# Attention with two heads per job: paired row halves for scores, paired column halves for values, scales folded into the queries

### Which function is being tuned?

```python
    def with_prev(t):
        tb = t.reshape(B, nb, W, ATTN_KV_HEADS, ATTN_HEAD_DIM)
        prev = jnp.concatenate([jnp.zeros_like(tb[:, :1]), tb[:, :-1]], axis=1)
        return jnp.concatenate([prev, tb], axis=2)

    kc, vc = with_prev(k), with_prev(v)
    scale = ATTN_HEAD_DIM ** -0.5
    s = jnp.einsum('bnqkgd,bnskd->bnkgqs', qb, kc,
                   preferred_element_type=jnp.float32) * scale
    qpos = jnp.arange(W)[:, None] + W
    kpos = jnp.arange(2 * W)[None, :]
    dist = qpos - kpos
    blk = jnp.arange(nb)[:, None, None]
    valid = (dist >= 0) & (dist < WINDOW) & (blk * W + kpos - W >= 0)
    slopes = alibi_slopes().reshape(ATTN_KV_HEADS, ATTN_GROUP)
    s = s - slopes[:, :, None, None] * dist.astype(jnp.float32)
    s = jnp.where(valid[None, :, None, None], s, MASK_VALUE)
    sink = jnp.broadcast_to(sinks.astype(jnp.float32).reshape(ATTN_KV_HEADS, ATTN_GROUP)[:, :, None, None],
                            s.shape[:-1] + (1,))
    p = jax.nn.softmax(jnp.concatenate([s, sink], axis=-1), axis=-1)[..., :-1]
    o = jnp.einsum('bnkgqs,bnskd->bnqkgd', p.astype(v.dtype), vc)
    return o.reshape(B, S, ATTN_WIDTH)
```

```python
scale = (MLA_NOPE_DIM + MLA_ROPE_DIM) ** -0.5
...
s = (jnp.einsum('bqhd,bkhd->bhqk', qn, k_nope)
     + jnp.einsum('bqhd,bkd->bhqk', qr, k_rot)).astype(jnp.float32) * scale
p = masked_softmax(s, key_idx[None, :] <= tc[:, None])
return jnp.einsum('bhqk,bkhd->bqhd', p.astype(v.dtype), v)
```

### Which lines change?

Each job now does two heads (`pairs`). The scores of the two heads are issued one behind the other, then the two bias matmuls; where heads are 64 wide, the first head lies in rows 0 to 63 of the array and the second in rows 64 to 127, and each writes a PSUM bank of its own. The 96-wide heads of the latent attention are paired as well, but both start at row 0. The values are multiplied for each query tile as soon as its copies are there, the two heads in turns, each in one half of the columns; one matmul then has 128 moving columns instead of up to 512. The scales go into the queries as they are evicted, so that the reduction can write the negated maximum at once and the separate scaling of the maximum falls away; the sum with the sink, the reciprocal and the gate run once for two heads. The bias with positions is multiplied by an identity times 0.125.

```diff
+    def a_scaled(dst, by):
+        return lambda bank, chain: nc.scalar.activation(dst, bank, ACT.Copy, scale=by)
...
-    def attention_stage(name, jobs, units, chunks=NT, turns=0, first=None, ahead=None):
-        n = len(jobs)
-        NS, NPB, NPT = 4, 4, 2
+    def attention_stage(name, pairs, units, chunks=NT, turns=0, sinks=None, ahead=None):
+        n = len(pairs)
+        NB, RPB, RPT = 2, 3, 3
         score_banks = (0, 1, 2, 7)
+        score = lambda j: ps[:, score_banks[j % 4]]
+        last_pair = [max(p for p, x in enumerate(pairs) if x["unit"] == u) for u in range(len(units))]
+        first_pair = [min(p for p, x in enumerate(pairs) if x["unit"] == u) for u in range(len(units))]
+        width = max(x["n"] for x in pairs)
         with ExitStack() as st:
-            prob = sb(st, name + "_prob", [P, NPB, max(j["n"] for j in jobs)])
-            ptT = sb(st, name + "_ptT", [P, 2, chunks, T])
-            mx = sb(st, name + "_mx", [P, 4, 4])
-            rs = sb(st, name + "_rs", [P, 4, 4])
-            names = ["scores", "negmax", "expd", "prob", "turned", "copied", "pv", "unit_out", "dve", "sinkexp"]
-            scores_ready, negmax_ready, exp_ready, prob_ready, turned, copied, pv_done, unit_out, dve, sinkexp = sems(
+            prob = sb(st, name + "_prob", [P, RPB, 2, width])
+            ptT = sb(st, name + "_ptT", [P, RPT, 2, chunks, P])
+            mx = sb(st, name + "_mx", [P, 4, 2])
+            less_sinks = sb(st, name + "_less", [P, HEADS])
+            eighth = sb(st, name + "_eighth", [P, P], BF16)
+            rs = sb(st, name + "_rs", [P, 4, 3, 2])
+            names = ["scores", "negmax", "expd", "prob", "turned", "copied", "pv", "unit_out", "dve", "eighth_made"]
+            scores_ready, negmax_ready, exp_ready, prob_ready, turned, copied, pv_done, unit_out, dve, eighth_made = sems(
                 st, " ".join(f"{name}_{x}" for x in names))
             block = st.enter_context(nc.Block())
-            groups = sorted({j["group"] for j in jobs})
-            last_job = {g: max(i for i, j in enumerate(jobs) if j["group"] == g) for g in groups}
-            unit_of = {g: u for u, un in enumerate(units) for g in un["groups"]}
-            side = {1 + (x * n) // turns for x in range(turns)}
+            side = [1 + (x * n) // turns for x in range(turns)]
...
+                def scores(p):
+                    x = pairs[p]
+                    if p >= NB:
+                        pe.wait_ge(exp_ready, 2 * (p - NB) + 2)
+                    for h in range(2):
+                        l, r = x["scores"][h]
+                        nc.tensor.matmul(score(2 * p + h)[:, 0:x["n"]], l, r, start=True, stop=False, skip_group_check=True)
+                    for h in range(2):
+                        r, a = x["bias"][h]
+                        nc.tensor.matmul(score(2 * p + h)[:, a:x["n"]], identb if x["sink"] is None else eighth[:], r, start=False, stop=True,
+                                         skip_group_check=True).then_inc(scores_ready, 1)
+
+                def turn(p):
+                    x = pairs[p]
+                    for h in range(2):
+                        j = 2 * p + h
+                        pe.wait_ge(prob_ready, j + 1)
+                        if j >= 2:
+                            pe.wait_ge(copied, j - 1)
+                        for c in range(x["n"] // P):
+                            mm = nc.tensor.transpose(ps[:, 3 + h, c * P:(c + 1) * P], prob[:, p % RPB, h, c * P:(c + 1) * P], ident)
+                        mm.then_inc(turned, 1)
+
+                def values(p):
+                    x = pairs[p]
+                    u = x["unit"]
+                    if u >= 2 and p == first_pair[u]:
+                    pe.wait_ge(copied, 2 * p + 2)
+                    for both in zip(x["pv"](0, bank, ptT[:, p % RPT, 0]), x["pv"](1, bank, ptT[:, p % RPT, 1])):
+                        for lhsT, rhs, out, start, stop in both:
+                            mm = nc.tensor.matmul(out, lhsT, rhs, start=start, stop=stop, skip_group_check=True)
+                if sinks is not None:
+                    pe.wait_ge(eighth_made, 1)
+                for p in range(n + 3):
+                    if p < n:
+                        scores(p)
+                    if 2 <= p < n + 2:
+                        turn(p - 2)
+                    if p >= 3:
+                        values(p - 3)
...
+                def maxima(p):
+                    x = pairs[p]
+                    m = mx[:, p % 4]
+                    for h in range(2):
+                        v.wait_ge(scores_ready, 2 * p + h + 1)
+                        if p >= 4 and h == 0:
+                            v.wait_ge(exp_ready, 2 * (p - 4) + 2)
+                        ins = nc.vector.tensor_reduce(m[:, h:h + 1], score(2 * p + h)[:, 0:x["n"]], AX.X, ALU.max, negate=True)
+                    if x["sink"] is not None:
+                        chain(ins)
+                        ins = nc.vector.tensor_tensor(m, m, less_sinks[:, x["sink"]::4], ALU.min)
+                    ins.then_inc(negmax_ready, 1)
+                def finish(p):
+                    x = pairs[p]
+                    r = rs[:, p % 4]
+                    v.wait_ge(exp_ready, 2 * p + 2)
+                    if x["sink"] is not None:
+                        chain(nc.vector.tensor_tensor(r[:, 0], r[:, 0], r[:, 1], ALU.add))
+                    chain(nc.vector.reciprocal(r[:, 2], r[:, 0]))
+                    if x["gate"] is not None:
+                        chain(nc.vector.tensor_tensor(r[:, 2], r[:, 2], x["gate"], ALU.mult))
+                    for h in range(2):
+                        pr = prob[:, p % RPB, h, 0:x["n"]]
+                        nc.vector.tensor_scalar(pr, pr, r[:, 2, h:h + 1], None, ALU.mult).then_inc(prob_ready, 1)
+                if sinks is not None:
+                    nc.vector.tensor_scalar(eighth[:], identb, 0.125, None, ALU.mult).then_inc(eighth_made, 1)
+                    tile, *loaded = sinks
+                    v.wait_ge(*loaded)
+                    chain(nc.vector.tensor_scalar(less_sinks[:], tile[:], -1.0, None, ALU.mult))
+                for p in range(n + 4):
+                    if p < n:
+                        maxima(p)
+                    if 1 <= p <= n:
+                        finish(p - 1)
+                    for x in range(side.count(p)):
+                    if done < len(units) and last_pair[done] <= p - 4:
+                        v.wait_ge(pv_done, last_pair[done] + 1)
+                        units[done](ps[:, 5 + done % 2], chain).then_inc(unit_out, 1)
...
+                def exps(p):
+                    x = pairs[p]
+                    r = rs[:, p % 4]
+                    act.wait_ge(negmax_ready, p + 1)
+                    if p >= RPB:
+                        act.wait_ge(turned, 2 * (p - RPB) + 2)
+                    if p >= 4:
+                        act.wait_ge(prob_ready, 2 * (p - 4) + 2)
+                    for h in range(2):
+                        less = mx[:, p % 4, h:h + 1]
+                        ins = nc.scalar.activation(prob[:, p % RPB, h, 0:x["n"]], score(2 * p + h)[:, 0:x["n"]], ACT.Exp,
+                                                   bias=less, accum_out=r[:, 0, h:h + 1])
+                        if x["sink"] is not None:
+                            head = x["sink"] + 4 * h
+                            ins = nc.scalar.activation(r[:, 1, h:h + 1], sinks[0][:, head:head + 1], ACT.Exp, bias=less)
+                def copy(p):
+                    c = pairs[p]["n"] // P
+                    if p >= RPT:
+                        act.wait_ge(pv_done, p - RPT + 1)
+                    for h in range(2):
+                        act.wait_ge(turned, 2 * p + h + 1)
+                        nc.scalar.activation(ptT[:, p % RPT, h, 0:c], ps[:, 3 + h, 0:c * P].rearrange("p (c q) -> p c q", c=c),
+                                             ACT.Copy).then_inc(copied, 1)
+                if sinks is not None:
+                    act.wait_ge(*sinks[1:])
+                for p in range(n + 2):
+                    if p < n:
+                        exps(p)
+                    if p >= 2:
+                        copy(p - 2)
+                    if ahead is not None and p in (n // 2, n // 2 + 1):
+                        ahead.make_hi(act, p - n // 2)
...
-    specs += [use("T", "act", a_copy(qT[:, i])) for i in range(2)]
+    specs += [use("T", "act", a_scaled(qT[:, i], 0.125)) for i in range(2)]
...
+        pairs, units = [], []
+        def window_pv(b):
+            def f(half, bank, pt):
+                tiles = range(max(b - 1, 0), b + 1)
+                return [(vt[:, kt, 64 * half:64 * half + 64], pt[:, c], bank[rows, b * P:(b + 1) * P], c == 0, kt == b)
+                        for c, kt in enumerate(tiles)]
+            return f
...
+            for b in range(NT):
+                k0 = max(b - 1, 0) * P
+                nk = (b + 1) * P - k0
```

(139 more changed lines are left out.)

8 lines of the change are left out of this document (removed).

### Where does the old version spend its time?

How to read it: one execution, slowest core, us unless ns; L and a number is a source line. 1 busy time by engine, 2 the same in 40 slices (tenths; PEclk the granted TensorE clock), 3 DMA queues, 4 the chain that set the end, 5 groups by cost and what they waited for, 6 DMA issues and landing times. The chain is left out here.

```text
span 2367.7 us, 24354 instructions
## 1 busy us (share of the span) xinstructions
PE 2040.2 (86%) x8002; PEld 1359.9 (57%) x8002; DVE 1585.8 (67%) x3456; ACT 477.7 (20%) x1073; POOL 828.9 (35%) x633
## 2 busy tenths in 40 slices
PE   5998779959798989989998889888866579999987
PEld 4875568748537966555655555555522257734455
DVE  4568745568999966666666666666777875346664
ACT  3344122122212320000000000000000132334551
POOL 3420034433110025665555455544566422300002
PEclk8997589979899989999999999999988789989998
DMA  7986879667473669999999999999999622100002
GB/s 285 356 307 214 274 287 390 232 256 260 167 292 122 217 262 396 402 402 402 402 402 403 404 402 402 402 403 404 402 401 401 253 95 85 54 36 1 1 1 71
DMA packets 203900, 648.09 MB, mean 274 GB/s; under 512 B 19840, under 2 KB 52736, under 8 KB 202496
## 3 DMA queue, kind: packets, MB, share of 16 engines
q1 hardware_dynamic: 118384, 335.60, 37.9%
q0 software_dynamic: 73728, 268.47, 28.8%
q10 hardware_dynamic: 11664, 42.47, 5.2%
HBM read 560.48 MB, written 85.98 MB: 273 GB/s over the span
## 5 line engine op out<-in xcount | busy, mean ns | idle before, releaser
L1643 PE MATMUL ps<-arena 128*128 128x512 f32 x1024 | 509.9, 645 | 150.3 <-DVE arena L1500 101.0
L1511 DVE CUSTOM_DVE_ANT_0 arena<-arena 128x1024 bf16<-128x1024 f32 x256 | 313.3, 1225 | 247.7 <-DMA arena<-u_rows,u_row 132.4
L1632 PE MATMUL ps<-rows_n,arena 128*128 128x256 f32 x2048 | 464.7, 379 | 0.0
L1632 PEld LDWEIGHTS ps<-rows_n,arena 128*128 128x128 f32 x2048 | 386.9, 190 | 95.7 <-issue 49.7
L1643 PEld LDWEIGHTS ps<-arena 128*128 128x128 f32 x1024 | 204.4, 206 | 400.9 <-issue 263.5
L1375 POOL DMA_INDIRECT arena<-u_rows,u_row x256 | 284.8, 1113 | 313.1 <-DMA gates<-arena 168.4
L1375 POOL DMA_INDIRECT arena<-in_v,expert x192 | 207.1, 1078 | 324.3 <-DVE arena L1532 297.2
L1532 DVE SCALAR_TENSOR_TENSOR arena<-arena,wt 128x1024 f32<-128x1024 f32 x192 | 246.2, 1283 | 0.5
L192 DVE STREAM_TRANSPOSE tdst<-tsrc 128x1024 f32<-128x1024 f32 x128 | 155.4, 1230 | 85.5 <-DMA u_rows<-tdst 41.0
L1609 ACT ACTIVATE ge<-dots 128x2 f32<-128x2 f32 x128 | 26.0, 203 | 909.7 <-DVE dots L1511 909.7
L237 POOL TENSOR_TENSOR in_wlo<-in_raw,in_whi 128x1024 fp32r<-128x1024 f32 x45 | 114.1, 2538 | 234.5 <-ACT in_whi L233 234.5
(11 more groups left out here) (409 smaller groups left out, 2936.4 us busy)
## 6 DMA issues: line engine op xcount, KB each, us to landing
tsrc<-in_u SPq DMA_DIRECT2D x128, 512.0 KB, 7.8
u_rows<-tdst SPq DMA_DIRECT2D x128, 512.0 KB, 6.2
arena<-in_u SPq DMA_DIRECT2D x128, 512.0 KB, 10.7
arena<-in_v SPq DMA_DIRECT2D x128, 512.0 KB, 12.1
in_raw<-in_panels ACTq DMA_DIRECT2D x37, 512.0 KB, 4.2
gates<-arena SPq DMA_DIRECT2D x8, 2048.0 KB, 8.8
arena<-gates SPq DMA_DIRECT2D x32, 512.0 KB, 18.7
mg_raw<-in_panels ACTq DMA_DIRECT2D x28, 512.0 KB, 6.8
```

The source lines that it names most:

```text
L1511: nc.vector.tensor_tensor_reduce(out=junk[:, n % 2], in0=u_slot[n % NU], in1=hrows[:, n // NPICK], scale=1.0, scalar=0.0, op0=ALU.mult, op ...
L1632: mm = nc.tensor.matmul(ps[:, j % 2, 0:TD], ud[:, j % RJ, k], rows_n2[:, 0, k], start=k == 0, stop=k == KD - 1)
L1643: mm = nc.tensor.matmul(ps[:, 4 + 2 * t + c], park[:, j % NPK, t * P:(t + 1) * P], vd[:, j % RJ, c * T:(c + 1) * T], start=j == 0, stop=j ...
```

### How long did it take before?

| | us |
|---|---|
| median of three runs | 2369.66 (2368.72 to 2372.24) |
| span of the profiled execution | 2367.7 |
| PE busy | 2040.2 (86%) |
| DVE busy | 1585.8 (67%) |
| ACT busy | 477.7 (20%) |
| POOL busy | 828.9 (35%) |
| first to last touch of the "wa" probabilities | 165.1 to 231.6 |
| first to last touch of the "ca" probabilities | 2117.1 to 2299.9 |

### What was expected?

The prediction took TensorE to bound the second attention stage, the first being less clear. It summed 38 us less in the second and 8 less in the first to 46 us, giving 2324 us, range 2298 to 2352.

### What happened to the run time?

Run time went down by 2.3%.

The changed kernel takes 2313.07 us (median of four runs, 2308.53 to 2313.46), beside 2369.19 us for the kernel before in the same measurement: ratio 0.9766, 95% interval 0.9749 to 0.9784, or 56 us less. It is faster.

The account below looks back on a forecast made before the run.

Parts of the forecast that it names:

- TensorE bounds the second stage: Second attention stage: TensorE was taken as the bound, busy for 181.15 of 188 us, VectorE for 127.37, ScalarE for 97.83.
- Of the four instructions of a score pair only the middle two overlap, 10 us: Second stage, scores of 64-wide heads: in-order issue lets a quarter of 16 x 2.6 us overlap, about 10 us saved.
- The values save 25 us: Second stage, value products in turns: nearly half of 24 x 2.30 us goes, less some exposed weight loads: 25 us.
- VectorE ends near 100 us and should not become the bound: Second stage: VectorE loses 96 scalings, 14.7 us, and half its reciprocals and gates, ending near 100 us, not the bound.
- The first stage gains 8 us: First attention stage: 8 us less, since both of its busy engines, TensorE and VectorE, lose work.
- The rival: Value products: column halves do not overlap, 128-column products expose loads, adding 39 us, about 2405 us; slower had 0.06.

### Why was the prediction right in sign and range, and where its steps failed?

The forecast was 2324 us with a range of 2298 to 2352, from 38 us less in the second attention stage and 8 less in the first. Measured were 2313.07 us after 2369.19. The sign and the range hold; the second stage came out near the forecast (39.8 us less, 185.8 to 146.0), partly by errors that cancel: the scores were priced too low, VectorE's part and the granted clock at nothing. The first stage gave 18.4 us, so its forecast was less than half. The agreement of the total is in part luck.

**The main cause.** Two heads share TensorE's array at the same time. The scores of two 64-wide heads, one on rows 0 to 63 and one on rows 64 to 127, take 1.07 us against 512 keys, where one head took 1.05; the values of two heads, each on half of the columns and in turns, take 2.78 us for four query tiles, where one took 2.30. With both overlaps undone and all else of the change kept, the kernel took 2374.16 us, 0.2% above the kernel before. With the scores alone apart (each head's bias product right behind its scores) it took 2344.40 us, with the values alone apart (one head's products after the other's) 2321.55 us.

The granted clock differed between these kernels, so the size is read where it was 1.00. Two 64-wide heads in both branches took 30.42 us before and 22.31 after, 26.18 with the scores apart, 24.40 with the values apart and 29.04 with both apart. So 6.7 of the 8.1 us gained are the two overlaps, and 1.4 us stay with the rest of the change. That the median with both apart shows nothing of this rest goes with a lower clock: 0.88 in the second stage and 0.50 in the first, against 0.94 and 0.72 before.

**"TensorE bounds the second stage"** was right: 179.74 of 185.8 us busy. Taking 96 scalings off VectorE in the kernel before changed that stage by 1.4 us only.

**"Of the four instructions of a score pair only the middle two overlap, 10 us"** was the step that failed most plainly. I took it that the second head could start only when both instructions of the first had begun. The trace has two in flight from the start and the other two from 0.54 us on, so the pair is as short as one head. In the trace the four query tiles of a pair take 2.97 us (0.42, 0.63, 0.85 and 1.07), and those of one head took 2.93 before (0.41, 0.63, 0.84 and 1.05; my estimate was 2.6); eight pair groups save 8 x (2 x 2.93 - 2.97), about 23 us of TensorE's work, not 10. The Trainium skill, "TensorEngine Tiling (Array Packing)", Key Properties, says that different tiles can execute loads and matmuls in parallel; the pair's 1.07 us agrees. The 96-wide heads, which start at the same row, show the contrast: 1.82 us for two, where one took 0.86. The pair's 1.07 us is also less than twice that 0.86, so it is an overlap and not only a shorter way from one product to the next.

**"The values save 25 us"** was near: 12 x (2 x 2.30 - 2.78) is 22 us of TensorE's work. The compressed branch's products, which had no term, overlapped too and give another 4 us (1.00 us for two heads, where it was 1.00 for one, in each of four units). With the 23 us of the scores this makes 49 of the 52 us by which TensorE's busy time fell. In time the value overlap was worth 8.5 us undone alone, and 30 us undone after the scores (2344.40 to 2374.16), of which 7.7 us are one stretch that fell to half clock.

**"VectorE ends near 100 us and should not become the bound"** held as it was said: VectorE is busy for 97.08 of 146 us. What failed is the price of its shorter work, which I put at nothing in the second stage. With the small instructions put back to one set for each head and the overlaps kept, the kernel took 2341.06 us, 28 us more, 15.8 of it in the second stage. They stand between a pair's scores and its turn, so a pair's way through the three engines gets longer though VectorE has time to spare: the exponentials waited 71.3 us for the maxima in place of 55.2. The 15.8 us are not all of this kind. Pieces of equal work at full clock in both kernels were 0.2 to 1.1 us longer, about 8 us in all by my estimate, and the rest lies where the clock was lower (0.89 over the stage in place of 0.94). With the overlaps undone as well, the same instructions cost 0.2 us of the stage, but 3.5 us in the pieces at full clock. That they cost more behind a relieved TensorE is likely; by how much, the runs leave open.

TensorE's work fell by 52 us and the stage by 39.8, so 12 us more of it are idle. TensorE now waits 17.1 us for ScalarE's copies of the turned blocks, and its loads 14.5 us for VectorE's normalised probabilities. The Trainium skill, "TensorEngine Tiling (Array Packing)", PSUM Bottleneck, warns that a faster TensorE can leave the copying out of PSUM as the bottleneck; the 17.1 us, 0.2 before, agree, with VectorE's share beside them.

**"The first stage gains 8 us"** was less than half of the 18.4 measured. Two things had no price. VectorE was a limit there of the same size as TensorE (58.69 and 57.59 of 66.5 us): folding the scales alone, on the kernel before, gave 5.0 us at an unchanged clock of 0.72. And the granted clock moved: 0.72 before, 0.82 after, 0.58 with the small instructions per head, where the stage lost 13.2 us, and 0.51 with the scores apart, where TensorE was busy for 63.24 of 65.6 us and the stage lost 17.5 us. How the 13.2 and the 17.5 us divide between the work and the clock no run separates.

**The granted clock in the second stage** had no term, and it hides what the parts gave. All of the stage's gain seems to lie in the part with 64-wide heads (129.4 to 85.5 us, 43.9 less), while from the first latent scores on the stage takes 60.5 us and took 56.4. But before, two stretches of the 64-wide part at clocks of 0.54 and 0.67 took 13.94 and 14.85 us, where the same work at 1.00 took 8.00 and 8.43, which is 12 of the 43.9 us; after, two stretches at 0.85 and 0.88 lost some 3 us in this way. The latent part ran at 1.00 throughout before and at 0.92 after. At 1.00 two latent heads take 12.10 and 12.43 us, where they took 13.00, so this part gains a little too; a pair at 0.78 took 15.49. The last latent pair, to the end of the stage, took 20.49 us in place of 17.37, partly at the lower clock; how much of that is the longer way of the last pairs through the engines is open. The turns there also wait 8.5 us for ScalarE's copies. Over the whole stage the mean clock was 0.94 before and after.

**The rival** (no overlap of the column halves, the additional value loads exposed, put at about 2405 us; 39 us on 2369.66 are 2409) did not come: in the changed kernel 160 value loads of one kind are busy for 8.6 us where 64 were for 8.1. Even with both overlaps undone the kernel took 2374.16 us, and two heads in both branches took 29.04 us at full clock where they took 30.42 before, so the additional loads did not show there either.

### What carries over to other kernels?

Products that use half of the rows or half of the columns are worth pairing, but order decides: put the two halves next to each other with no full-width product between them, and let the halves take turns where there are many short products. Give a price to short instructions that stand between two steps of another engine, even where their own engine has time to spare: here they cost 15.8 us of one stage. Before a difference between two kernels is put down to a part of the change, compare equal pieces of work at equal granted clock: by whole stages these instructions cost 15.8 us with the overlaps and 0.2 without, by pieces at full clock about 8 and 3.5, and the 96-wide heads, which seem to lose 4.1 us, gain 0.6 to 0.9 us a pair.

### What did the runs show of the hardware that was not expected?

- Two float32 products on the two row halves, writing different PSUM banks, ran side by side although each is two instructions: 1.07 us for both, 1.05 for one. A bf16 product over all rows between them ended it (1.05 us each).
- One product of 64 rows took longer than one of 96: 1.05 against 0.86 us for 512 columns, and 0.41 against 0.33 for 128, from its start to that of the bias product, at a granted clock of 1.00. Why is open.
- Sixteen value instructions on column halves took 1.02 us in turns and 1.51 us one head after the other.
- In the first stage the granted clock was lower where TensorE was busier: 0.51 with 63.24 of 65.6 us busy (scores apart), 0.82 with 35.30 of 48.10 us busy (changed). The Trainium skill, "TensorE: Matmul & The Clock Gate", Part 1, ties the granted clock to how busy TensorE has been; in these two runs it went the other way over the stage, and the measurement decides. Half-clocked work fills more time as busy, which is part of it; why the clock stayed low for nearly all of that stage is open.
- The clock also fell with no idle time ahead of it. With both overlaps undone TensorE was busy for all of the 28 us from 2160 to 2188, with a granted clock of 1.00 until about 2169, of 0.50 until about 2186 and of 1.00 again. Why is open.
